# A short unread product of 64 or 32 columns at the end of each group of the FFN's up stage

**Profiler page.** How to read it: one execution, slowest core, us unless ns; L and a number is a source line. 1 busy time by engine, 2 the same in 40 slices (tenths; PEclk the granted TensorE clock), 3 DMA queues, 4 the chain that set the end, 5 groups by cost and what they waited for, 6 DMA issues and landing times.

```text
span 1701.4 us, 28886 instructions
## 1 busy us (share of the span) xinstructions
PE 1667.3 (98%) x11194; PEld 1523.6 (90%) x11194; DVE 1008.9 (59%) x1437; ACT 877.7 (52%) x1264; POOL 21.8 (1%) x46
## 2 busy tenths in 40 slices
PE   8999999999999999999999999989999999999997
PEld 8989998879999999999998888878998888898885
DVE  5566667566666656666664544474666455775555
ACT  6355556455555545455553444453534695755455
POOL 3000000000000000000000000010000000000000
PEclk9999999999999999999999999999999999999998
DMA  7655541545555566565565665655565557555641
GB/s 235 201 153 146 149 137 60 191 146 172 187 183 178 174 194 197 185 185 185 185 204 180 213 195 178 197 147 162 174 178 171 161 148 247 185 173 176 196 148 64
DMA packets 154574, 295.09 MB, mean 173 GB/s; under 512 B 13428, under 2 KB 15624, under 8 KB 153592
## 3 DMA queue, kind: packets, MB, share of 16 engines
q1 hardware_dynamic: 153512, 289.76, 55.2%
q0 software_dynamic: 944, 4.14, 0.7%
q10 hardware_dynamic: 32, 0.01, 0.0%
HBM read 291.51 MB, written 2.10 MB: 173 GB/s over the span
## 4 chain that ended last, share of the span: by engine, by line
PE 95%; DVE 2%; ACT 1%; issue 0%; DMA 0%; ACTq 0%; SPq 0%; DVEq 0%
PE bank L1487 29%; PE bank L1488 29%; PE bank L1489 29%; PE bank L1543 1%; PE upper L1629 1%; PE upper L1632 1%; PE upper L1543 1%; ACT junk L522 1%; PE upper L1646 1%; PE upper L1744 1%; DVE hT_lo L922 0%; DMA x_tok<-in_x 0%; DVE w_lo L891 0%; PE upper L1660 0%; PE upper L1659 0%
## 5 line engine op out<-in xcount | busy, mean ns | idle before, releaser
L891 DVE TENSOR_TENSOR w_lo<-raw,w_hi 128x1024 fp32r<-128x1024 f32 (+1 forms) x548 | 654.5, 1208 | 546.6 <-ACT w_hi L464 545.1
L464 ACT ACTIVATE w_hi<-raw 128x1024 fp32r<-128x1024 f32 (+1 forms) x548 | 568.4, 1047 | 592.8 <-PE bank L1489 588.0
L1487 PE MATMUL bank<-hT_hi,w_hi 128*128 128x256 f32 x2272 | 638.9, 281 | 0.5 <-DVE hT_lo L922 0.3
L1488 PE MATMUL bank<-hT_lo,w_hi 128*128 128x256 f32 x2272 | 636.2, 280 | 0.0
L1489 PE MATMUL bank<-hT_hi,w_lo 128*128 128x256 f32 x2272 | 636.2, 280 | 0.0
L1487 PEld LDWEIGHTS bank<-hT_hi,w_hi 128*128 128x128 f32 x2272 | 433.1, 191 | 1.9 <-issue 0.8
L1488 PEld LDWEIGHTS bank<-hT_lo,w_hi 128*128 128x128 f32 x2272 | 427.4, 188 | 0.0
L1489 PEld LDWEIGHTS bank<-hT_hi,w_lo 128*128 128x128 f32 x2272 | 427.1, 188 | 0.0
L1487 PE MATMUL bank<-w_hi,hT_hi 128*128 128x512 f32 x672 | 264.7, 394 | 0.0
L1489 PE MATMUL bank<-w_hi,hT_lo 128*128 128x512 f32 x672 | 261.8, 390 | 0.0
L1488 PE MATMUL bank<-w_lo,hT_hi 128*128 128x512 f32 x672 | 261.5, 389 | 0.0
(11 more groups left out here) (345 smaller groups left out, 1085.2 us busy)
## 6 DMA issues: line engine op xcount, KB each, us to landing
raw<-in_w_in SPq DMA_DIRECT2D x180, 512.0 KB, 3.8
raw<-in_w_up SPq DMA_DIRECT2D x176, 512.0 KB, 4.4
raw<-in_w_down SPq DMA_DIRECT2D x80, 512.0 KB, 4.7
raw<-in_w_out SPq DMA_DIRECT2D x64, 512.0 KB, 4.4
raw<-in_w_xkv SPq DMA_DIRECT2D x16, 512.0 KB, 4.1
raw<-in_w_down SPq DMA_DIRECT2D x16, 256.0 KB, 3.2
raw<-in_w_xq SPq DMA_DIRECT2D x8, 512.0 KB, 3.7
raw<-in_w_xo SPq DMA_DIRECT2D x8, 512.0 KB, 4.6
```

What stands on the lines that cost most here:

```text
L464: act.activation(w_hi[:, s, at:at + n], raw[:, s, 0:n], ACT.Copy).then_inc(hi_ready, 1)
L891: dve.tensor_tensor(w_lo[:, s, at:at + n], raw[:, s, 0:n], w_hi[:, s, at:at + n].bitcast(F32), ALU.subtract).then_inc(lo_ready, 1)
L1487: pe.matmul(o, l_hi, r_hi, start=start, stop=False, skip_group_check=True)
L1488: pe.matmul(o, l_hi, r_lo, start=False, stop=False, skip_group_check=True)
```

**Timings so far.**

| | before |
|---|---|
| median of 3 runs | 1702.05 us (1702.03 to 1703.49) |
| profiled execution, its own time | 1703.46 us |
| its span | 1701.4 us |
| PE busy | 1667.3 us, 98% |
| DVE busy | 1008.9 us, 59% |
| ACT busy | 877.7 us, 52% |
| chain that ended last, share of PE | 95% |
| DMA, mean over the span | 173 GB/s |

**Reference program.**

```python
# D_MODEL 2048, D_FF 5632, CONV_WIDTH 3; w_up is (2048, 11264), w_down (5632, 2048)
h = rmsnorm(x, pre_ffn_g[l])
u = causal_dwconv(h @ w_up[l], conv_w[l], conv_b[l])
gate, val = jnp.split(u, 2, axis=-1)
y = (jax.nn.gelu(gate, approximate=True) * val) @ w_down[l]
x = x + rmsnorm(y, post_ffn_g[l])
```

**Patch.** TensorE gets one more product after each group of the up stage: the 128x128 high part of the first block of the activations as the stationary operand, and the first 64 columns (after a gate group) or 32 columns (after a value group) of the same block as the moving one. The result goes to bank 4, no semaphore is waited for or raised, and nothing reads it.

```diff
--- before.py
+++ after.py
@@ -1687,11 +1687,17 @@
                 pe.wait_ge(x_added, n)
             stay_warm(7, 8)
             phase(2, work, 12, 6)
+            def nudge(n):
+
+                pe.matmul(bank[4][:, 0:n], hT_hi[:, 0, 0:P], hT_hi[:, 0, 0:n], start=True, stop=True)
+
             for e in range(2):
                 group(GROUP["w_up"][e], "T", 0, 16, first=2 if e == 0 else None)
+                nudge((64, 32)[e])
             with pe.Fori(1, 11) as i:
                 for e in range(2):
                     group(GROUP["w_up"][e], "T", i, 16)
+                    nudge((64, 32)[e])
             for i in range(2):
                 for e in range(2):
                     group(GROUP["w_down"][e], "tok", i, 48, kcs=DOWN, a_hi=g_hi, a_lo=g_lo, chunks=True)
```

**Estimate beforehand.** The prediction took TensorE as the limit of the up stage, through the rate of its long products. Its sum was 1702 + 2 (short products) - 18 (faster rate) = 1686 us, range 1683.5 to 1704.5.

**Outcome.** The edit hardly moved the run time (-0.46%).

| | before | after |
|---|---|---|
| median | 1702.88 us (6 runs, 1702.03 to 1703.84) | 1694.47 us (6 runs, 1692.84 to 1697.67) |
| ratio after / before | | 0.9954, 95% interval 0.9941 to 0.9967 |
| span of the profiled execution | 1701.4 us | 1692.4 us |

The change makes the kernel 0.46% faster, about 8 us, half of the 16 us forecast.

The account below looks back on a forecast made before the run.

Parts of the forecast that it names:

- TensorE bounds the stage, and a gain can only come from the spacing of its products: Up stage: TensorE busy all 60 us of each stretch, no wait in its way; long products follow every 117.8 ns.
- The rate is a state that outlasts what sets it: Long products, up stage: the rate is a pipeline state lasting until something breaks the sequence; 118 or 113 ns a product.
- 21 fast groups: Up stage: the break leaves the fast rate behind, so all groups after the first gain 4.5 ns a product.
- The term for the gain: Up stage: 21 groups x 192 products x 4.5 ns = 18 us saved.
- The price of the short product: Behind each up-stage group: 81 ns for each short product, about 2 us for 22.
- the plain cost: Up stage: short products cost time and shift no rate, 1703 to 1704 us; within 0.2% had chance 0.32.
- The case of one length only: Up stage: only one of the two short-product lengths shifts the rate; time near 1695 us, no separate chance given.
- The rival with 1707 us: Up stage: no shift, or back after every second group; 22 breaks cost 5 us; slower by over 0.2% had chance 0.12.

**Why the prediction was half right.**

**The main cause.** The long product of the up stage (128x128 stationary, 256 moving columns) runs at one of two lasting rates, 117.8 ns or 113.3 ns from start to start, at the same full clock. The kernel before ran all 22 groups at the slow one. A short product can switch the rate: behind 64 columns the fast rate holds whichever was there, behind 32 columns the other one than was there. With 64 behind the gate groups and 32 behind the value groups, each 64 switches to the fast rate and each 32 back to the slow one, so 11 of the 22 groups are fast. With a single product of 64 columns, behind the first group, all 21 later groups were fast and the kernel took 1683.67 us, 0.989 of the time before, against 0.9954 for the change as made. The 10.8 us between these two are what the repeated products give away, and most of it goes with the 32-column ones: with 64 columns after every group all 21 later groups were fast again and the kernel took 1686.35 us, 8.1 us less than with the change as made.

**TensorE bounds the stage, and a gain can only come from the spacing of its products: right.** TensorE was busy for all of every 60 us stretch before and after, and the count of products in such a stretch rose from 511 or 512 to 519 or 522. ScalarE and VectorE work for 30 to 40 us of it.

**The rate is a state that outlasts what sets it: right.** It was read from a later stage of the kernel before, where eight short products divide a stretch at 118 ns from one at 113 ns. The run with one short product settles it: every later group of the stage took 21.76 us, 192 x 113.3 ns, also across the loop's branch.

**The step that failed: 21 fast groups.** The prediction took any break of the sequence as one that leaves the fast rate, from a single example which began in the slow one. That example says nothing of what a break does to a stream that is already fast. Here half of the breaks come while it is fast, and with 32 columns they undo the gain. The switching back stood in the prediction only as a rival. The trace of the kernel before already held a break with that outcome, in an earlier stage, where nine other short products stand between 54.93 and 55.76 us. Of the same long products (the first bracket of a row is their count, those that only reach into the window included) 179 fall into 20 us ahead of it, the fast rate, and 172 behind it, the slow one:

```profile
34.00:54.00 20.00, 20.00 (x179) 20.00 (x178) 9.41 (x10) 11.76 (x13) 0.00 (x0) 1.00 0.66 206
56.00:76.00 20.00, 20.00 (x172) 20.00 (x172) 9.27 (x10) 7.05 (x8) 0.00 (x0) 1.00 0.61 184
```

In the stage from which the example was taken, five further breaks, of 16 short products each, began and ended at the fast rate. Both outcomes were there to be read. The term for the gain was 21 x 192 x 4.5 ns = 18 us; measured, it is 11 x (22.615 - 21.76) = 9.4 us, where 22.615 us is half of the pair before (45.23) and 21.76 half of the pair with one short product in all (43.52).

**The price of the short product: too low by a third.** The prediction took 81 ns, from eight short products in a row. Measured are 0.14 us with 64 columns after every group (43.80 - 43.52 = 0.28 us a pair, for two). For the change as made: a fast and a slow group without short products would take 21.76 + 22.615 = 44.375 us, and the pair takes 44.62, so its two products cost 0.245 us. 22 of them cost 2.7 us, where about 2 us were forecast. The 81 ns leave out the disturbed steps at the ends of a break, which the prediction counted in its rival alone. The 64-column product follows the long one ahead of it at the usual 0.12 us and the next long product starts only 0.03 us after it, but the one after that comes a further 0.20 us later. So the break takes 0.35 us from the last long product (448.60) to the second behind it (448.95), where two steps at the slow rate take 0.236: 0.11 us more. The rest of the 0.14 us is the few steps that still come at the slow rate before the fast one sets in.

**The sum, mended:** 1702.9 - 9.4 + 2.7 = 1696.2 us, and the stage itself became 6.8 us shorter by the timeline. The measured median, 1694.47 us, lies 1.7 us below, which is within what the interval of the ratio leaves open (5.6 to 10.0 us of gain). The stated range, 1683.5 to 1704.5 us, held the time, but it reached from the full gain to the plain cost and so says little for the mechanism.

**The case of one length only (near 1695 us): the right time for a reason that isn't the right one.** It assumed that one length shifts the rate and the other does nothing. Both shift it: 32 columns after every group gave the same alternation of 21.8 and 22.8 us and 1694.56 us, in one run. Had 32 columns done nothing, the groups would all have been fast after the first 64, as one single product showed.

**The rival with 1707 us** had the short product shift the rate not at all, or back after every second group, and cost up to 0.25 us a break. The switching back does happen, but a break costs 0.12 us, and the fast half pays more than that.

**Against the figure for an isolated product.** This case's traces show 113.3 and 117.8 ns for the same fp32r product of 256 columns with a weight load ahead of each, and which of the two holds depended on what ran before. The Trainium skill, "TensorE: Matmul & The Clock Gate", section "Back-to-back issue gap", gives N / 2.4 + 2.5 ns for the gap between isolated warm products, from which an estimate at 256 columns is 109 ns, and says that in a stream of weight loads and products both together set the spacing. Both measured rates lie above that estimate.

**What to carry to other kernels.**

Where TensorE is busy all the time, measure the distance from start to start of the same product in every stage, not its recorded duration (0.28 us at either rate here) and not the busy share: a difference of 4% between stages can be a state that one cheap product switches. Set it once and then leave the stream alone; before repeating a break, find out what it does to the good state as well as to the bad one, and look for breaks that the trace already holds, in every stage, before trusting one example. Read the outcome group by group, since a mean over groups that alternate looks like half an effect.

**What the runs showed of the hardware.**

- The same stream of fp32r products with 256 moving columns ran at 117.8 ns or at 113.3 ns each at a granted clock of 1.00, for hundreds of microseconds at either (22 groups at the slow rate in the kernel before, 21 at the fast one behind a single short product).
- The switch isn't immediate. Behind the 64-column product at 448.72 us the starts lie near 0.12 us apart up to 449.42 (448.95, 449.07, 449.19, 449.30, 449.42), then 0.11. Even in a stream that was already fast, the first few long products behind a 64-column one come at about 0.118 us (with 64 columns after every group, five steps from 448.26 to 448.85) before it is fast again.
- The length counts in this stage: from the fast rate, 32 columns led to the slow rate at all 35 such breaks of the seven changed kernels' profiles, and 64 columns to the fast one at all 30. From the slow rate both led to the fast one, 32 columns at all 17 breaks and 64 at all 23. No other length, stationary operand or place within a group was tried.
- The rule doesn't carry over to other breaks. Behind the nine short products at 55 us the long ones ran at the slow rate in the profiles of seven of the eight kernels (172 or 173 in the 20 us from 56 us), and at the fast one in that of the kernel with 32 columns after every group (179), though the program is the same up to there. What decided it isn't shown.

```profile
56.00:76.00 20.00, 20.00 (x179) 20.00 (x178) 9.40 (x10) 7.80 (x8) 0.00 (x0) 1.00 0.64 186
```

- In the records, the weight load of the next product starts with the product ahead of it at either rate (slow: product 448.36, load 448.37; fast: product 424.63, load 424.63). So the traces don't show what inside the engine makes the two rates, and that stays open. That the break acts through its columns, and not through its extra weight load, is shown only in so far as the same load with 32 and with 64 columns gave different outcomes.
